# A Mamba-2 scan on one core: running sums spread by DMA, and its diagonal part in two halves of TensorE's columns

## The chip, the core and the metric

The kernel runs on one core of one Trainium2 chip. The metric is the time on the device, in microseconds (us). Three executions before the change took 2249.43 to 2251.53 us, median 2250.75 us.

## What is computed

A decoder trunk of two layers over 512 tokens of width 1024, float32. Each layer is half a SwiGLU feed-forward block, a token mixer, and another half block, all with RMS norms and a modulation from a conditioning vector. The mixer of the first layer is Mamba-2; only that part is touched. After an input projection, a causal convolution over four tokens and a SiLU, it scans 32 heads of 64 features in 8 groups of 4 heads, in 4 chunks of 128 tokens:

```python
X = (x * dt[..., None]).reshape(b, nc, CHUNK, g, r, p)
a_cs = jnp.cumsum(a, axis=-1)                       # a = dt * A, by chunk
seg = a_cs[..., :, None] - a_cs[..., None, :]
Lmat = jnp.exp(jnp.where(causal, seg, -jnp.inf))
CB = jnp.einsum("bclgn,bcsgn->bcgls", Cc, Bc)
y_diag = jnp.einsum("bcgrls,bcsgrp->bclgrp", CB[:, :, :, None] * Lmat, X)
decay_to_end = jnp.exp(a_cs[..., -1:] - a_cs)
chunk_states = jnp.einsum("bclgn,bcgrl,bclgrp->bcgrpn", Bc, decay_to_end, X)
# state <- state * exp(a_cs[..., -1]) + chunk_states, from chunk to chunk
y_off = jnp.einsum("bclgn,bcgrpn,bcgrl->bclgrp", Cc, prev, jnp.exp(a_cs))
```

Then y + D * x is gated with silu(z), normalized over each group's 256 features, and projected out.

## The kernel before

All activations stand transposed, features on the 128 partitions and the 512 tokens along the free axis. The weights come as a stream of slabs of 128 x 1024 (512 KB), issued by SP into a ring of four. For each slab ACT makes a rounded copy (`prep_hi`, L226), DVE the remainder (`prep_lo`, L231), and TensorE uses it as 8 tiles with three matmuls each (`use_slab`, L236 to L238), which gives float32 accuracy out of the faster float32r form. Every engine has its own instruction list in a fixed order, and semaphores join them.

The mixer (`ssm_tensor`, `ssm_scalar`, `ssm_vector`) begins with the first four slabs of group 0, a small product for dt, and a chain of small DVE operations that makes dt and a for each token. Then a loop runs over the groups, two per turn, the last two written out. A group uses six slabs: two for its gate z (0 and 1), and four (2 to 5) for the next group's x (two tiles), B and C. ACT copies each of these four out of its bank with the first tap (`conv_scalar`, L764), DVE adds the other three (`conv_vector`, L773), ACT takes the SiLU (L779). The four chunks of the group's own scan lie between the slabs:

- `scan_a_tensor`: transposes of x and B (L649, L650), the product C·B (L651), and four float32r matmuls of 512 columns (L655) that add up `ta_hi` and `ta_lo` (a times a triangle, made by `decays` on DVE, L932) in two ways: the sums between two tokens, and those from the chunk's start. ACT takes Exp of both banks (`scan`, L817 and L820).
- `mix` on DVE: x times dt into `x_pad`, in which each head's 64 columns stand beside 64 zeros; x times its decay to the chunk's end (L947); the masked C·B (L950); `el` times that (L953); and the decays from the start times C (L958).
- `scan_b_tensor`: per pair of heads two matmuls of `x_pad` and two of the padded state into one bank (L667, L671), and the chunk's new state (L675). `carry` brings the state on (L971, L973).

At the group's end DVE adds D * x and multiplies by silu(z) (L996, L1000), ACT squares both tiles (L842), TensorE sums the squares over the partitions with ones (L734), ACT makes the inverse root (L847, L850), and DVE and ACT scale the result and split it into `y_hi` and `y_lo` (L1007, L853, L1012). The convolution of the next group's fourth tile follows slab 5. In the last group two half products of the output projection stand in the place of the missing slabs.

Of the kernel before, what the change touches and what calls it, by code (L numbers as in the profile page):

```python
# [25 lines left out]
P = 128  # L26
D = 1024
T = 512
DT = D // P
# [64 lines left out]
def trunk(nc, w_stream, w_mod, w_dt, x_in, c_in, cols_in, ssm_cols_in, ssm_rows_in, att_rows_in, out):  # L94
    ctx = ExitStack()
    with ctx:  # L96
# [39 lines left out]
        with ExitStack() as s:  # L136
# [12 lines left out]
            ta_hi = sb(s, "ta_hi", [P, HPG, P], F32R)  # L149
            ta_lo = sb(s, "ta_lo", [P, HPG, P], F32R)  # L150
            el = sb(s, "el", [P, HPG, P])
            x_pad = sb(s, "x_pad", [P, 2, 2, P])
            state = sb(s, "state", [P, 2, 2, P])
# [3 lines left out]
            after_r = sb(s, "after_r", [P, P], F32R)  # L157
            ones_r = sb(s, "ones_r", [P, P], F32R)
# [5 lines left out]
            a_hi_tok = sb(s, "a_hi_tok", [P, NCH, HEADS], F32R)  # L164
            a_lo_tok = sb(s, "a_lo_tok", [P, NCH, HEADS], F32R)
            ssm_cols = sb(s, "ssm_cols", [P, NSSM])
            chunk_dec = sb(s, "chunk_dec", [P, HPG])
            ee = sumsq[:, :].rearrange("p (h l) -> p h l", h=HPG)
# [412 lines left out]
        def ffn_vector(dve, k, n0, g, st, mod0, cols_before, halved=False, last=False):  # L581
# [50 lines left out]
        ta_ready, turned, seg_ready, sum_ready = sem("ta_ready"), sem("turned"), sem("seg_ready"), sem("sum_ready")  # L632
        el_ready, ee_ready = sem("el_ready"), sem("ee_ready")
        cd_ready = sem("cd_ready")
        g_ready, mixed, y_done, st_done, state_ready = (
            sem("g_ready"), sem("mixed"), sem("y_done"), sem("st_done"), sem("state_ready"))
        gate_step, gsq_ready, gstat_done, grs_step = (
            sem("gate_step"), sem("gsq_ready"), sem("gstat_done"), sem("grs_step"))
# [3 lines left out]
        chunk = [slice(c * P, (c + 1) * P) for c in range(NCH)]  # L642

        def scan_a_tensor(pe, g, pp, c):

            if c == 0:
                pe.wait_ge(silu_x, 4 * g + 4)
            for i in range(2):
                nc.tensor.transpose(bank[4][:, i * P:(i + 1) * P], xs[:, pp, i, chunk[c]], ident[:, :])  # L649
            nc.tensor.transpose(bank[4][:, 2 * P:3 * P], bc[:, pp, 0, chunk[c]], ident[:, :])  # L650
            nc.tensor.matmul(cb, bc[:, pp, 0, chunk[c]], bc[:, pp, 1, chunk[c]], start=True, stop=True).then_inc(turned, 1)  # L651
            pe.wait_ge(ta_ready, 4 * g + c + 1)
            for n, (tri, ready) in enumerate(((after_r, seg_ready), (ones_r, sum_ready))):
                for part in (ta_hi, ta_lo):
                    mm = nc.tensor.matmul(bank[5 + n][:, :], tri[:, :], part[:, :, :].rearrange("p h l -> p (h l)"),  # L655
                                          start=(part is ta_hi), stop=(part is ta_lo))
                mm.then_inc(ready, 1)

        def scan_b_tensor(pe, g, c):
# [13 lines left out]
            mm.then_inc(y_done, 1)  # L673
            if c < NCH - 1:
                nc.tensor.matmul(bank[7][:, 0:HPG * HDIM], b_tok[:, :], x_dec[:, :, :].rearrange("p h d -> p (h d)"),  # L675
                                 start=True, stop=True).then_inc(st_done, 1)

        def ssm_tensor(pe):
# [15 lines left out]
            for c in range(NCH):  # L694
# [5 lines left out]
            pe.wait_ge(soft_dve, SOFT_A + 1)  # L700
            nc.tensor.matmul(bank[5][:, 0:NCH * HEADS], after[:, :], a_tok[:, :, :].rearrange("p c h -> p (c h)"),
                             start=True, stop=True).then_inc(dec_done, 1)

            def group(i, pp, last=False):
                g = 2 * i + pp
                b4 = n4 + 1 + 3 * i

                def slab(s):
                    if s < 2:
# [5 lines left out]
                    use_slab(pe, b4, 6 * pp + s, bank[s % 2][:, :], h_hi, h_lo)  # L715

                slab(0)
                scan_a_tensor(pe, g, pp, 0)
                slab(1)
                for c in range(NCH):  # L720
                    if c and not last:
                        slab(c + 1)
                    if c in (1, 2) and last:
                        pe.wait_ge(z_read, 2 * g + c)
                        pe.wait_ge(y_lo_ready, ONE + 8)
                        use_slab(pe, b4, 6 * pp + c + 1, bank[c - 1][:, :], y_hi, y_lo, 0, 8, 16)
                    scan_b_tensor(pe, g, c)
# [9 lines left out]
            with pe.Fori(0, GROUPS // 2 - 1) as i:  # L737
                group(i, 0)
                group(i, 1)
            group(GROUPS // 2 - 1, 0)  # L740
            group(GROUPS // 2 - 1, 1, last=True)

            for j in range(2):
                use_slab(pe, S_OUT // 4, 2 + j, bank[j][:, :], y_hi, y_lo, 8, 8, 16,
                         lambda f: pe.wait_ge(y_lo_ready, ONE + f + 1))
            for j in range(2, DT - 1):
                pe.wait_ge(x_ready, x_before(2) + j - 1)
# [838 lines left out]
```

## Time and profile before

| | |
|---|---|
| median of three runs | 2250.75 us |
| the profiled execution | 2249.22 us |
| its span, first to last instruction | 2247.3 us |
| TensorE matmul rows busy | 2152.0 us (96%) |
| VectorE busy | 1235.4 us (55%) |
| ScalarE busy | 848.4 us (38%) |
| mean granted TensorE clock | 0.987 of full speed |

A busy TensorE row is pipelined, so its share is not its share of the peak; a cost is better read from the distance between two starts. A float32 matmul leaves two records, a float32r one leaves one. Times in the views are counted from the span's start; brackets give the idle time before a row and what ended it. The mixer runs from about 404 to 900 us.

### The profile page before, as it was taken

The numbers are of one execution on the slowest core, as the hardware profiler recorded it, in microseconds if no ns is written. First come the engines' busy times: TensorE is split into PE (matmuls) and PEld (weight loads), VectorE is DVE, ScalarE is ACT, GpSimd is POOL, SyncE is SP. The second block draws the span as 40 slices with busy tenths as digits, with TensorE's granted clock in tenths as the row PEclk, the third lists the DMA queues.
The fourth block names the chain that finished last, engine by engine and source line by source line (L and its number), as shares of the span: only waits on it lengthen the run. The fifth ranks groups of instructions, "written<-read, shape, count | busy, mean of one in ns | idle before, by whom it ended". The sixth has DMA issues, their size and how long they took to land. (4 is left out here: it accounts for less than half of the span.)

```text
span 2247.3 us, 28900 instructions
## 1 busy us (share of the span) xinstructions
PE 2152.0 (96%) x10542; PEld 1807.0 (80%) x10542; DVE 1235.4 (55%) x2024; ACT 848.4 (38%) x1235; POOL 9.2 (0%) x30
## 2 busy tenths in 40 slices
PE   4999999899999999899999989999998899999998
PEld 2888888788888878788888878888887778888887
DVE  6555466778887763655556653333345765333323
ACT  4333322554445542422222344443134645322212
POOL 0000000000000000000000000000010000000000
PEclk8999999999999999999999999999999999999999
DMA  7555576112211113455547522223322012223231
GB/s 296 202 191 194 176 249 236 63 57 85 66 65 65 57 57 106 150 186 199 199 173 251 181 75 93 93 93 103 113 94 66 1 47 85 93 93 101 96 112 66
DMA packets 77528, 276.80 MB, mean 123 GB/s; under 512 B 8592, under 2 KB 11152, under 8 KB 77328
## 3 DMA queue, kind: packets, MB, share of 16 engines
q1 hardware_dynamic: 77456, 275.81, 35.7%
q8 instruction: 49, 0.80, 0.2%
q14 instruction: 23, 0.19, 0.0%
HBM read 273.68 MB, written 2.10 MB: 123 GB/s over the span
## 5 line engine op out<-in xcount | busy, mean ns | idle before, releaser
L236 PE MATMUL bank<-h_hi,w_hi_sb 128*128 128x512 f32 (+1 forms) x1984 | 757.6, 382 | 41.4 <-DVE h_lo L369 27.6
L237 PE MATMUL bank<-h_lo,w_hi_sb 128*128 128x512 f32 (+1 forms) x1984 | 749.0, 378 | 0.0
L238 PE MATMUL bank<-h_hi,w_lo_sb 128*128 128x512 f32 (+1 forms) x1984 | 748.5, 377 | 0.0
L231 DVE TENSOR_TENSOR w_lo_sb<-raw,w_hi_sb 128x1024 fp32r<-128x1024 f32 x356 | 419.9, 1197 | 124.9 <-ACT w_hi_sb L226 120.7
L236 PEld LDWEIGHTS bank<-h_hi,w_hi_sb 128*128 128x128 f32 x1984 | 376.1, 190 | 119.5 <-issue 21.5
L237 PEld LDWEIGHTS bank<-h_lo,w_hi_sb 128*128 128x128 f32 x1984 | 376.3, 190 | 69.0 <-issue 1.7
L238 PEld LDWEIGHTS bank<-h_hi,w_lo_sb 128*128 128x128 f32 x1984 | 376.1, 190 | 68.5
L226 ACT ACTIVATE w_hi_sb<-raw 128x1024 fp32r<-128x1024 f32 x356 | 352.7, 1031 | 86.7 <-PE bank L238 85.9
L236 PE MATMUL bank<-a_hi,w_hi_sb 128*128 128x512 f32 (+1 forms) x792 | 290.1, 366 | 0.0
L237 PE MATMUL bank<-a_lo,w_hi_sb 128*128 128x512 f32 (+1 forms) x792 | 289.4, 365 | 0.0
L238 PE MATMUL bank<-a_hi,w_lo_sb 128*128 128x512 f32 (+1 forms) x792 | 289.4, 365 | 0.0
L601 DVE TENSOR_TENSOR tmp<-tmp,bank 128x512 f32<-128x512 f32 x88 | 60.5, 688 | 413.5 <-ACT tmp L564 236.4
L564 ACT ACTIVATE tmp<-bank 128x512 f32<-128x512 f32 x88 | 52.6, 598 | 433.9 <-PE bank L238 433.7
L306 DVE SCALAR_TENSOR_TENSOR mod_raw<-mod_raw,c_row 128x1024 f32<-128x1024 f32 x144 | 175.6, 1220 | 33.3 <-DMA mod_raw<-w_mod 32.1
L237 PEld LDWEIGHTS bank<-a_lo,w_hi_sb 128*128 128x128 f32 x792 | 149.4, 189 | 24.3
L236 PEld LDWEIGHTS bank<-a_hi,w_hi_sb 128*128 128x128 f32 x792 | 149.4, 189 | 24.2
L238 PEld LDWEIGHTS bank<-a_hi,w_lo_sb 128*128 128x128 f32 x792 | 149.4, 189 | 24.0
L323 ACT ACTIVATE tmp<-x_trunk 128x512 f32<-128x512 f32 x42 | 26.6, 633 | 334.0 <-DVE x_trunk L501 286.8
L604 DVE TENSOR_TENSOR a_lo<-tmp,a_hi 128x512 f32 (+1 forms) x88 | 60.9, 693 | 79.2 <-ACT a_hi L566 79.2
L501 DVE SCALAR_TENSOR_TENSOR x_trunk<-bank,gate_col,x_trunk 128x512 f32<-128x512 f32 x28 | 21.0, 750 | 132.3 <-PE bank L238 132.3
L566 ACT ACTIVATE a_hi<-tmp 128x512 f32 (+1 forms) x88 | 55.6, 632 | 98.6 <-DVE tmp L601 98.6
L376 DVE SCALAR_TENSOR_TENSOR tmp<-x_trunk,scale_col,rstd 128x256 f32<-128x256 f32 (+1 forms) x96 | 50.1, 532 | 34.1 <-issue 16.7
(200 smaller groups left out, 1880.7 us busy)
## 6 DMA issues: line engine op xcount, KB each, us to landing
raw<-w_stream SPq DMA_DIRECT2D x356, 512.0 KB, 4.4
mod_raw<-w_mod SPq DMA_DIRECT2D x144, 512.0 KB, 4.4
first_mod<-w_mod SPq DMA_DIRECT2D x16, 512.0 KB, 14.5
x_trunk<-x_in SPq DMA_DIRECT2D x1, 2048.0 KB, 10.5
trunk_out<-x_trunk SPq DMA_DIRECT2D x2, 512.0 KB, 3.0
trunk_out<-x_trunk SPq DMA_DIRECT2D x4, 256.0 KB, 2.1
c_row<-c_in SPq DMA_DIRECT2D x1, 512.0 KB, 4.2
att_rows<-att_rows_in SPq DMA_DIRECT2D x1, 136.0 KB, 4.5
```

The source lines that it names most:

```text
L226: nc.scalar.activation(w_hi_sb[:, s, 0:width], raw[:, s, 0:width], ACT.Copy).then_inc(w_hi, 1)
L231: nc.vector.tensor_tensor(w_lo_sb[:, s, 0:width], raw[:, s, 0:width], w_hi_sb[:, s, 0:width], ALU.subtract).then_inc(w_lo, 1)
L236: nc.tensor.matmul(ps, s_hi, m_hi, start=start, stop=False)
L237: nc.tensor.matmul(ps, s_hi, m_lo, start=False, stop=False)
L238: return nc.tensor.matmul(ps, s_lo, m_hi, start=False, stop=stop)
L306: nc.vector.scalar_tensor_tensor(w, w, 1.0, c_row[:, :], ALU.mult, ALU.mult, accum_out=to).then_inc(mod_step, 1)
L323: nc.scalar.activation(tmp[:, 0, :], x[:, j, :], ACT.Square).then_inc(sq_ready, 1)
L376: nc.vector.scalar_tensor_tensor(tmp[:, j % 2, at], x[:, j, at], scale_col[:, j:j + 1], rstd[:, at], ALU.mult, ALU.mult).then_inc(t_ready, 1)
L564: nc.scalar.activation(tmp[:, 0, :], bank[2 * u][:, :], ACT.Silu).then_inc(silu_done, 1)
L566: nc.scalar.activation(a_hi[:, f, :], tmp[:, 1, :], ACT.Copy).then_inc(a_hi_ready, 1)
L601: nc.vector.tensor_tensor(tmp[:, 1, :], tmp[:, 0, :], bank[2 * u + 1][:, :], ALU.mult).then_inc(a_ready, 1)
L604: nc.vector.tensor_tensor(a_lo[:, f, :], tmp[:, 1, :], a_hi[:, f, :], ALU.subtract).then_inc(a_lo_ready, 1)
```

## The change

- The running sums of a are made once, before group 0: three float32 matmuls (`sum_decays`, inside slab 0) give the decay to the end, the sums from the start, and sums counted from the chunk's middle (`from_mid`). The last two are transposed inside slab 1 (`turn_sums`), copied by ACT (one with Exp), stored to two small tensors in HBM, and read back with each row spread over the partitions: `load_sums` (one DMA per group, 1 MB) and `load_decays` (six per group, 64 KB each), all issued on ACT.
- `scan` on ACT makes `el` from them: four Relu with the token's own sum as bias, and one Exp. The matmuls L655, `decays` on DVE and the second Exp are gone.
- The diagonal part is one matmul per head of 64 stationary columns into one half of the bank's partitions. The state's part has two matmuls per chunk in a bank of its own, and DVE multiplies it by the loaded decays and adds it (`gather`). ACT puts D * x there first (`skip`).
- The two tiles' squares are one ACT operation; DVE adds their halves (`gsum_ready`), and the statistics need one matmul.
- All groups are written out. In the last one, four half products of the output projection stand among the scan instead of two, and `w_out`'s order in the stream follows.

```diff
             for i in range(2):
                 nc.tensor.transpose(bank[4][:, i * P:(i + 1) * P], xs[:, pp, i, chunk[c]], ident[:, :])
-            nc.tensor.transpose(bank[4][:, 2 * P:3 * P], bc[:, pp, 0, chunk[c]], ident[:, :])
+            if c < NCH - 1:
+                nc.tensor.transpose(bank[4][:, 2 * P:3 * P], bc[:, pp, 0, chunk[c]], ident[:, :])
...
-            pe.wait_ge(ta_ready, 4 * g + c + 1)
-            for n, (tri, ready) in enumerate(((after_r, seg_ready), (ones_r, sum_ready))):
-                for part in (ta_hi, ta_lo):
-                    mm = nc.tensor.matmul(bank[5 + n][:, :], tri[:, :], part[:, :, :].rearrange("p h l -> p (h l)"),
-                                          start=(part is ta_hi), stop=(part is ta_lo))
-                mm.then_inc(ready, 1)
...
             if c:
                 pe.wait_ge(state_ready, 3 * g + c)
+                for pair in range(2):
+                    nc.tensor.matmul(bank[5][:, chunk[pair]], state[:, pair, :], bc[:, pp, 1, chunk[c]],
+                                     start=True, stop=True)
             for pair in range(2):
-                ps = bank[2 + pair][:, chunk[c]]
                 for r in range(2):
-                    mm = nc.tensor.matmul(ps, x_pad[:, r, pair, :], el[:, 2 * pair + r, :],
-                                          start=(r == 0), stop=(c == 0 and r == 1))
-                if c:
-                    for r in range(2):
-                        mm = nc.tensor.matmul(ps, state[:, r, pair, :], ee[:, 2 * pair + r, :],
-                                              start=False, stop=(r == 1))
+                    mm = nc.tensor.matmul(y_bank(c, pair)[r * HDIM:(r + 1) * HDIM, :], x_dt[:, 2 * pair + r, :],
+                                          el[:, c % 2, 2 * pair + r, :], start=True, stop=True)
...
+            def sum_decays(k):
+                if k == 4:
+                    pe.wait_ge(soft_dve, SOFT_A + 1)
+                    a = a_tok[:, :, :].rearrange("p c h -> p (c h)")
+                    nc.tensor.matmul(bank[5][:, 0:NCH * HEADS], after[:, :], a, start=True, stop=True)
+                    nc.tensor.matmul(bank[6][:, 0:P], upto[:, :], a, start=True, stop=True)
+                    pe.wait_ge(from_mid_ready, 1)
+                    nc.tensor.matmul(bank[6][:, P:2 * P], from_mid[:, :], a, start=True, stop=True).then_inc(dec_done, 1)
...
-                for t in range(2):
-                    pe.wait_ge(gsq_ready, 2 * g + t + 1)
-                    mm = nc.tensor.matmul(bank[7][:, :], ones[:, :], zs[:, t, :], start=(t == 0), stop=(t == 1))
-                mm.then_inc(gstat_done, 1)
+                else:
+                    use_slab(pe, S_OUT // 4, 2, bank[4][:, :], y_hi, y_lo, 0, 8, 16)
+                pe.wait_ge(gsum_ready, g + 1)
+                nc.tensor.matmul(bank[7][:, :], ones[:, :], zs[:, 0, :], start=True, stop=True).then_inc(gstat_done, 1)
+                if last:
+                    use_slab(pe, S_OUT // 4, 3, bank[6][:, :], y_hi, y_lo, 0, 8, 16)
...
+        def load_sums(act, g):
+            act.dma_start(sums[:, :, :, :].rearrange("p c h l -> p c (h l)"),
+                          sums_rows[:, g, :].partition_broadcast(P)).then_inc(sums_loaded, 16)
+
+        def load_decays(act, g):
+            for r in range(2):
+                for c in range(1, NCH):
+                    act.dma_start(decays[r * HDIM:(r + 1) * HDIM, c - 1, :, :],
+                                  decay_rows[c, g, :, r, :].partition_broadcast(HDIM)).then_inc(decays_loaded, 16)
...
                 if not last:
                     silu_tiles(act, g + 1, 1 - pp, range(2))
-                for t in range(2):
-                    act.wait_ge(gate_step, 4 * g + 2 * t + 2)
-                    nc.scalar.activation(zs[:, t, :], tmp[:, t, :], ACT.Square).then_inc(gsq_ready, 1)
+                act.wait_ge(gate_ready, g + 1)
+                nc.scalar.activation(zs[:, :, :], tmp[:, :, :], ACT.Square).then_inc(gsq_ready, 1)
                 if not last:
+                    load_decays(act, g + 1)
                     conv_scalar(act, g + 1, 1 - pp, 3, used + 6, bank[1][:, :])
...
+                def gather(c):
+                    t = tmp[:, :, chunk[c]]
+                    if c == 0:
+                        dve.wait_ge(xd_ready, 2 * g + 2)
+                    dve.wait_ge(y_done, 4 * g + c + 1)
+                    nc.vector.tensor_tensor(t, t, y_bank(c), ALU.add).then_inc(y_step, 1)
+                    if c:
+                        d = decays[:, c - 1, :, :]
+                        dve.wait_ge(decays_loaded, 96 * (g + 1))
+                        nc.vector.tensor_tensor(d, d, bank[5][:, 0:2 * P].rearrange("p (q l) -> p q l", q=2),
+                                                ALU.mult).then_inc(y_step, 1)
+                        dve.wait_ge(y_step, 10 * g + 3 * c)
+                        nc.vector.tensor_tensor(t, t, d, ALU.add).then_inc(y_step, 1)
...
                 if not last:
                     conv_vector(dve, g + 1, 1 - pp, 3, bank[1])
-                    decays(g + 1, 0)
+                dve.wait_ge(gsq_ready, g + 1)
+                nc.vector.tensor_tensor(zs[:, 0, :], zs[:, 0, :], zs[:, 1, :], ALU.add).then_inc(gsum_ready, 1)
```

VectorE at the end of a group, before (bank0 and bank1 hold the next group's B and C out of slabs 4 and 5):

```order
L773 SCALAR_TENSOR_TENSOR bc<-bank0,ssm_cols,bc 128x509 [waits conv_step]
L996 SCALAR_TENSOR_TENSOR tmp<-xs,ssm_cols,bank2 128x512 [waits y_lo_ready,silu_z,y_done]
L1000 TENSOR_TENSOR tmp<-tmp,zs 128x512 [waits gate_step]
L996 SCALAR_TENSOR_TENSOR tmp<-xs,ssm_cols,bank3 128x512
L1000 TENSOR_TENSOR tmp<-tmp,zs 128x512 [waits gate_step]
L773 SCALAR_TENSOR_TENSOR bc<-bank1,ssm_cols,bc 128x511 [waits conv_init]
```

and now:

```order
L802 SCALAR_TENSOR_TENSOR bc<-bank0,ssm_cols,bc 128x509 [waits conv_step]
L1039 TENSOR_TENSOR tmp<-tmp,bank3 128x2x128 [waits y_done]
L1043 TENSOR_TENSOR decays<-decays,bank5 128x256 [waits decays_loaded]
L1046 TENSOR_TENSOR tmp<-tmp,decays 128x2x128 [waits y_step]
L1064 TENSOR_TENSOR tmp<-tmp,zs 128x1024 [waits y_step,silu_z]
L802 SCALAR_TENSOR_TENSOR bc<-bank1,ssm_cols,bc 128x511 [waits conv_init]
L802 SCALAR_TENSOR_TENSOR bc<-bank1,ssm_cols,bc 128x510 [waits conv_step]
L802 SCALAR_TENSOR_TENSOR bc<-bank1,ssm_cols,bc 128x509 [waits conv_step]
L1068 TENSOR_TENSOR zs<-zs 128x512 [waits gsq_ready]
```

The addition of the squares (L1068), which releases the statistics matmul, stands behind the convolution that reads slab 5.

ScalarE at the same place, before:

```order
L837 ACTIVATE zs<-zs 128x512 [waits z_read] x2
L779 ACTIVATE xs<-xs 128x512 [waits conv_step] x2
L842 ACTIVATE zs<-tmp 128x512 [waits gate_step] x2
L764 ACTIVATE bc<-bank1,ssm_cols 128x512 [waits slab_used]
L779 ACTIVATE bc<-bc 128x512 [waits conv_step] x2
```

and now:

```order
L811 DMA sums<-sums_rows 128x4x512 [waits el_ready]
L902 ACT_TABLE_LOAD
L902 ACTIVATE zs<-zs 128x512 [waits z_read] x2
L808 ACTIVATE xs<-xs 128x512 [waits conv_step] x2
L906 ACTIVATE zs<-tmp 128x1024 [waits gate_ready]
L817 DMA decays<-decay_rows 64x2x128 x6
L793 ACTIVATE bc<-bank1,ssm_cols 128x512 [waits slab_used]
```

Six DMA issues came between the square and the copy of slab 5's result, and one ahead of the table load.

ScalarE before the first chunk of group 0, now (before, the four SiLU and the Exp of `dd_tok` were all that stood between the copies out of the banks and group 0):

```order
L836 ACTIVATE dd_tok<-bank5 128x128 [waits dec_done]
L839 ACTIVATE tmp<-bank6 128x128 [waits sums_turned]
L840 ACTIVATE tmp<-bank6 128x128
L842 DMA sums_rows<-tmp 128x128 [waits rows_ready]
L843 DMA decay_rows<-tmp 128x128
L808 ACT_TABLE_LOAD
L808 ACTIVATE xs<-xs 128x512 [waits conv_step] x2
L808 ACTIVATE bc<-bc 128x512 [waits conv_step] x2
L811 DMA sums<-sums_rows 128x4x512 [waits rows_stored]
L817 DMA decays<-decay_rows 64x2x128 x6
L859 ACTIVATE zs<-bank0 128x512 [waits gstat_done,slab_used]
L868 ACTIVATE el<-sums,acs 128x128 [waits sums_loaded]
```

The way through HBM stands between the transposed sums and the first `el`.

## Rows read from the trace of the kernel before

**Rows 1.** Busy time by stretch: us, PE, PEld, DVE, ACT, POOL, clock, DMA, GB/s.
```profile
546.00:594.30 48.30, 48.25 (x248) 40.14 (x247) 38.69 (x78) 25.15 (x36) 0.00 (x0) 1.00 0.20 65
1312.50:1317.50 5.00, 4.66 (x11) 3.65 (x12) 4.89 (x6) 3.21 (x3) 0.00 (x0) 0.50 0.65 214
```
**Rows 2.** Timeline of PE, first products of groups 0 and 7: start, us, what.
```profile
456.91 1.05 PE L667 MATMUL bank<-el,x_pad 128*128 128x128 f32 x8
...
794.07 1.05 PE L667 MATMUL bank<-el,x_pad 128*128 128x128 f32 x8
```
**Rows 3.** Timeline of PE, one middle step, from chunk's products to next slab.
```profile
561.59 0.60 PE L667 MATMUL bank<-el,x_pad 128*128 128x128 f32 x4
...
563.80 0.38 PE L649 MATMUL bank<-ident,xs 128*128 128x128 f32 x2
...
564.27 0.48 PE L655 MATMUL bank<-ta_hi,after_r 128*128 128x512 f32 x1
...
565.27 0.39 PE L236 MATMUL bank<-h_hi,w_hi_sb 128*128 128x512 f32 x1
```
**Rows 4.** Timeline of PE, the same group's last products and its statistics.
```profile
579.86 0.60 PE L667 MATMUL bank<-el,x_pad 128*128 128x128 f32 x4
...
587.11 1.88 PE L734 MATMUL bank<-zs,ones 128*128 128x512 f32 x4
588.42 0.80 PE L236 MATMUL bank<-h_hi,w_hi_sb 128*128 128x512 f32 x1
```
**Rows 5.** Timeline of PE, at the first matmul of dt (32 stationary columns).
```profile
425.29 0.28 PE L238 MATMUL bank<-h_hi,w_lo_sb 128*128 128x256 f32 x1
425.41 0.39 PE L236 MATMUL bank<-h_hi,wdt_hi 128*32 128x512 f32 x1
```
**Rows 6.** Timeline of ACT, the conv copy of tile 2 in that group.
```profile
580.20 0.78 ACT L764 ACTIVATE bc<-bank,ssm_cols 128x512 f32<-128x512 f32 x1 [4.02 <-PE bank L238]
```
**Rows 7.** Timeline of DVE in the same group.
```profile
578.18 1.22 DVE L231 TENSOR_TENSOR w_lo_sb<-raw,w_hi_sb 128x1024 fp32r<-128x1024 f32 x1
...
581.13 0.75 DVE L773 SCALAR_TENSOR_TENSOR bc<-bank,ssm_cols,bc 128x511 f32<-128x511 f32 x1 [1.73 <-ACT bc L764]
582.03 1.64 DVE L773 SCALAR_TENSOR_TENSOR bc<-bank,ssm_cols,bc 128x510 f32<-128x510 f32 x2 [0.15 <-DVE bc L773]
```
**Rows 8.** Timeline of SP's queue, two issues in a row.
```profile
404.01 0.43 SPq L1362 DMA_DIRECT2D wdt<-w_dt  x1
404.49 0.43 SPq L1363 DMA_DIRECT2D ssm_rows<-ssm_rows_in  x1
```
**Rows 9.** Timeline of PE, the first matmul after a long wait in another stage.
```profile
1312.84 0.79 PE L236 MATMUL bank<-h_hi,w_hi_sb 128*128 128x512 f32 x1 [7.40 <-DVE w_lo_sb L231]
```
**Rows 10.** Timeline of PE, from the end of dt to slab 0 of group 0.
```profile
439.56 0.49 PE L701 MATMUL bank<-a_tok,after 128*128 128x128 f32 x2 [1.40 <-DVE a_tok L911]
...
442.01 0.79 PE L236 MATMUL bank<-h_hi,w_hi_sb 128*128 128x512 f32 x1 [1.97 <-DVE bc L773]
```
**Rows 11.** Timeline of ACT at the same place.
```profile
439.30 1.28 ACT L779 ACT_TABLE_LOAD   x1
440.59 1.15 ACT L779 ACTIVATE xs<-xs 128x512 f32<-128x512 f32 x2
```
**Rows 12.** The page's part 6, DMA issues: KB each, median us from issue to landing.
```profile
raw<-w_stream SPq DMA_DIRECT2D x356, 512.0 KB, 4.4
...
x_trunk<-x_in SPq DMA_DIRECT2D x1, 2048.0 KB, 10.5
...
att_rows<-att_rows_in SPq DMA_DIRECT2D x1, 136.0 KB, 4.5
```
**Rows 13.** Timeline of PE in the last group.
```profile
817.58 0.71 PE L667 MATMUL bank<-el,x_pad 128*128 128x128 f32 x4 [2.25 <-DVE sumsq L958]
...
821.86 3.46 PE L734 MATMUL bank<-zs,ones 128*128 128x512 f32 x4 [2.23 <-ACT zs L842]
...
830.22 0.50 PE L236 MATMUL bank<-y_hi,w_hi_sb 128*128 128x512 f32 x1 [0.40 <-DVE y_lo L1012]
```

More of the change, by code:

```diff
@@ L148, in trunk @@
                 after = sb(r, "after", [P, P])
[L149 to L153, printed above, removed]
+                from_mid = sb(r, "from_mid", [P, P])
+            x_dt = sb(s, "x_dt", [P, HPG, HDIM])
+            el = sb(s, "el", [P, 2, HPG, P])
+            state = sb(s, "state", [P, 2, P])
+            sums = sb(s, "sums", [P, NCH, HPG, P])
+            decays = sb(s, "decays", [P, NCH - 1, 2, P])
             gm_t = sb(s, "gm_t", [P, P])
@@ L698, in ssm_tensor, with turn_sums, group, slab @@
             use_pair_half(pe, n4, 2, bank[2:4], h_hi, h_lo, 1)
[L700 to L709, printed above, removed]
+            def sum_decays(k):
[6 more added lines that the diff above has]
+                    nc.tensor.matmul(bank[6][:, P:2 * P], from_mid[:, :], a, start=True, stop=True).then_inc(dec_done, 1)
+            def turn_sums(k):
+                if k == 1:
+                    pe.wait_ge(acs_ready, 1)
+                    nc.tensor.transpose(bank[6][:, 2 * P:3 * P], acs[:, :], ident[:, :])
+                    nc.tensor.transpose(bank[6][:, 3 * P:4 * P], cd_all[:, :], ident[:, :]).then_inc(sums_turned, 1)
+                if k == 7:
+                    pe.wait_ge(ends_ready, 1)
+                    nc.tensor.matmul(bank[5][:, P:2 * P], ones[:, :], gm_t[:, :], start=True,
+                                     stop=True).then_inc(ends_spread, 1)
+            def group(g):
+                pp = g % 2
+                last = g == last_group
+                def slab(s, ready=None):
+                    if g == 0 and s < 2:
+                        pe.wait_ge(conv_step, 3 * (s + 1))
+                    elif s < 2:
                         pe.wait_ge(conv_step, 3 * (4 * g + 3 + s))
@@ L832, in group @@
                     if s == 1:
-                        prep_hi(act, b4, 6 * pp + 2)
-                        prep_hi(act, b4, 6 * pp + 3)
+                        prep_hi(act, n4, l0 + 2)
+                        prep_hi(act, n4, l0 + 3)
+                        skip()
+                if not last:
+                    act.wait_ge(el_ready, 4 * g + 4)
+                    load_sums(act, g + 1)
                 for t in range(2):
@@ L853, in group @@
                     nc.scalar.activation(y_hi[:, 2 * g + t, :], tmp[:, t, :], ACT.Copy).then_inc(y_hi_ready, 1)
[L855 to L866 removed]
+            for g in range(GROUPS):
+                group(g)
+            for j in range(DT):
+                for l in ((6 + j,) if j < 4 else (2 * j + 2, 2 * j + 3)):
+                    prep_hi(act, S_OUT // 4, l)
                 if j < DT - 1:
@@ L1013, in group @@
                                             ALU.subtract).then_inc(y_lo_ready, 1)
-            decays(0, 0)
-            with dve.Fori(0, GROUPS // 2 - 1) as i:
-                group(i, 0)
-                group(i, 1)
-            group(GROUPS // 2 - 1, 0)
-            group(GROUPS // 2 - 1, 1, last=True)
+            for g in range(GROUPS):
+                group(g)
             dve.wait_ge(y_lo_ready, ONE + 16)
```

249 lines of the change are left out of this document (129 added, 120 removed).

## The prediction

> **What bounds the kernel now.** The page's first part comes first: TensorE's matmul row is busy 96% of the span, as the table above has it, so time is gained where TensorE's own work shrinks, or lost where it is made to wait. The stretch view then shows the scan: in one group's 48.3 us PE is busy 48.25, DVE 38.69 and ACT 25.15, with the granted clock at 1.00 (the first row of [rows 1]). Matmuls are pipelined, so I cost them by the distance between starts. From the first scan matmul of group 0 (456.91) to that of group 7 (794.07) there are seven groups: 337.16 / 7 = 48.17 us each [rows 2]. In one middle step [rows 3] the products take 2.21 (561.59 to 563.80): x_pad's for two pairs of heads, the state's for two, and the new state, five parts with the same number of columns, 0.44 each. Transposes and C·B take 0.47 (to 564.27), the running-sum matmuls 1.00 (to 565.27). Their four matmuls of 512 columns and a slab's follow each other alike: a slab is 24 of 0.227, 5.44 us. The wait brackets of PE's timeline give the rest: the scan's ends cost waits, its inside none.
>
> **TensorE's work per group.** Removed: the running-sum matmuls, 4 x 1.00; half of the state products in three chunks, 3 x 0.44 = 1.33; the transpose of B in the last chunk, 0.11; one of two statistics matmuls. Three of that line's four records lie between 587.11 and 588.42 [rows 4], so a record is 0.437 and a matmul (two) 0.87. With 4.00 the sum is 6.3 us, and 48.17 - 6.3 = 41.85 if TensorE never waits.
>
> The diagonal part keeps its four matmuls of 128 columns, now with 64 stationary columns. I cost them as before, 0.89 a chunk. The nearest row is the first dt matmul with 32 stationary columns [rows 5]: 0.39 long like one with 128 (565.27, [rows 3]), and started 0.12 after its predecessor of 256 columns, so a narrow tile is neither quicker nor shows a pause. The bounds: if the two halves run side by side, -0.45 a chunk; if each change of shape drains, a matmul's 0.39 less its 0.23, 0.16 twice, +0.3 a chunk. The Trainium skill, TensorEngine Tiling, Key Properties, states both: tiles work independently, and a change of tiling mode drains TensorE; rows of this case show neither.
>
> **The end of a group: a new wait.** The statistics matmul now waits for gsum, and on VectorE gsum stands behind the conv of tile 3, which reads the result of slab 5. TensorE has nothing queued but that matmul, so from slab 5's end it waits for ACT's conv copy, three DVE conv steps and gsum. Before, ACT's squares alone released it. The walk, from the start of the last chunk's products (579.86, [rows 4]):
> - conv copy of tile 2 ends 1.12 later (580.20 + 0.78), its DVE conv at 3.81 (581.13, then 582.03 + 1.64) [rows 6, 7].
> - The last gather: three 256-element operations at half of a conv step's 0.75 [rows 7], 1.1: 4.9. The gate over 1024 elements as the 1024-wide subtraction, 1.22 [rows 7]: 6.1. The square over 1024 as two Silu of 512 [rows 11], 1.15: 7.3.
> - Six DMA issues now stand on ACT ahead of the conv copy of tile 3. No row shows an issue on ACT. SP's rows are nearest: two issues start 0.48 apart and last 0.43 each [rows 8]. I take 0.45, the length and a little of the gap: 2.7, so 10.0. The bounds are 0 and 0.48. The Trainium skill, DMA: Bandwidth & Descriptors, Anatomy of one DMA, has about 50 ns for a sequencer's dispatch of the GpSimd path; SP's rows here are over eight times that, and by 50 ns the sum below would be near no change.
> - Copy 0.78, the handover 0.15, conv 2.54: 13.5. gsum over 512 elements as a conv step, 0.75 [rows 7]: 14.2.
>
> TensorE itself reaches that wait at 0.45 + 0.89 + 5.44 + 0.1 = 6.9. So it stands still 7.3 us. After such a gap it restarts at half clock: after 7.40 us idle (1312.84) a matmul of 512 takes 0.79 [rows 9], and the next 5 us hold 11 of them in 4.66, 0.42 each, with 0.50 granted (the second row of [rows 1]). Ten such matmuls lose 0.2 each, 2.1 us. A group is then 41.85 + 7.3 + 2.1 = 51.25, **3.1 us more than before, x 7 = +21.6** (group 7 has no tile to convolve for a next group).
>
> The groups are now written out instead of looped over. I cost that at nothing: the out projection is written out already, with a slab's spacing.
>
> The inside of the group stays covered. From the start of a middle chunk's products DVE needs 3.8 (conv), 0.9 (state), 1.1 (gather) and 1.7 (mix), 7.5 in all; TensorE takes 2.23 + 5.44 = 7.67. ACT's four Relu and one Exp (some 1.5) fit, now that they wait for no matmul. If DVE were dearer by 0.3 there, the chunks would be its own. gather also takes decays: its loads have a whole group's time. The next group's sums are issued at about 1.2 and read after the next slab 0, near 23: 1 MB has 21 us.
>
> **The start.** Before, PE idles 1.40 and 1.97 around one matmul, and the first slab (442.01, a matmul of 0.79) runs slow [rows 10]; B0, the first products, come at 456.91. Now slab 0 follows at about 438.0 (the work before ends at 439.56 - 1.40) with three 0.22 matmuls inside: 444.1. Slab 1, with three more: about 450.0, and the transposes end at 450.5. But B0 needs the sums: two transposes at 445.0, copy and Exp of 128 columns, half a 512-wide Silu's 0.58, 0.3 each, 445.8; two DMA issues, 446.7; table load 1.28 and four Silu 2.4 (two take 1.15), 450.4 [rows 11]; the 1 MB broadcast, between 4.4 (512 KB) and 10.5 (2 MB) [rows 12], about 6.4: 456.8; four Relu of 128 columns, between a quarter and a half of a Silu each, 0.9; table load 1.28, Exp 0.6, product with the handover 0.8: 460.4. B0 is 3.5 late and the 10 us gap costs the clock 2.1: **+5.6**. The two row stores of 64 KB (512 KB of loads take 4.4) are hidden under table load and Silus; without those they would show. What speaks for a slower broadcast: 136 KB of att_rows, spread over the partitions, took 4.5, as long as 512 KB of a slab [rows 12]. At about 2.5 us per 136 KB (4.5 less the 2 that any transfer might take) the sums would land after 19 us, 13 later.
>
> **The end.** Before, from 794.07 the three slabs W0, W1, W2 end at 831.7 (830.22 and six matmuls) [rows 13]: 37.6, of which 16.3 are slabs and 21.3 scan work and waits (2.25, 2.23, 0.40) with a statistics matmul at half clock (3.46 shown). Now: 1.8 + 2.23 + 2.12 for the first three chunks, a wait for the last mix (DVE needs 1.6 + 0.9 + 1.1 + 1.3 = 4.9 from the third chunk's start, PE is done at 2.1) of 2.8, then 1.33 and 0.87, some 0.4 of pipeline starts: 11.6. W2 and W3 cover gate and norm. **-9.7**.
>
> **Sum.** +21.6 + 5.6 - 9.7 = +17.5. The profiled execution took 2249.2 us (its span 2247.3), 1.5 under the median 2250.75 of the three runs; I keep to it: 2249.2 + 17.5 = **2267 us**. About 0.2%, 4.5 us, is what a measurement can tell from no change here, 2246.2 to 2255.2.
>
> **Rivals.**
> - *DMA issues hold ACT little.* Place: the six issues ahead of the conv copy. 45 issues (6 x 7 and three at the start) at 0.45 are 20 us of the sum. Under 0.05 us each the kernel is not slower, under 0.15 it is within 0.2%. At nil: 2267 - 20 = **2247**; the gap is still 4.6, long enough for the half clock. For it: no row of an issue on ACT. Against it: SP's rows.
> - *Column halves run side by side.* Of -0.45 a chunk only the first counts fully and the third about 0.35, since DVE (7.5) is as long as PE in the middle: 0.8 x 8 = 6.4, **2261**. With the rival above, **2240**.
> - *Drains, or a slow broadcast*: 32 x 0.3 = +10, **2277**; sums 13 us later, **2280**.
> - *The gaps don't lower the clock*: -2.1 x 8 = -17, **2250**. The gap of 7.40 [rows 9] and the slow slab after 1.97 [rows 10] speak against it.
> - *The new wait is not met* and the change gives what it takes away: 2267 - 7 x 9.4 = **2201**. The order of DVE's rows at the group's end speaks against it.
>
> **Chances.** Forecast (2262 to 2273) 0.45; halves side by side 0.15; drains or slow broadcast 0.12; cheap issues 0.14, half of it below 2246.2; halves and cheap issues 0.05; no lowered clock 0.06; wait not met 0.03. Faster: 0.07 + 0.05 + 0.03 = 0.15. Same: 0.07 + 0.06 = 0.13. Slower: 0.72. The range 2245 to 2281 leaves out the cases at 2240 and 2201 and the tails of the others.
>
> **What would show it.** PE idle before the statistics matmul 7 times, some 7 us each, put down to DVE's gsum; half-clock slabs after each; groups 51 us apart; ACT's conv copy of tile 3 late by its DMA issues, whose length its queue rows give; B0 near 460; no 2.2 us gaps in the last group. Wrong would be: gaps under 5 us, groups under 48.2 apart, or idle before the products of the middle chunks (DVE bound).

## The result, and the profile after

| | before | after |
|---|---|---|
| median | 2251.14 us (4 runs, 2249.43 to 2253.35) | 2269.30 us (4 runs, 2267.06 to 2269.49) |
| the profiled execution, its span | 2249.22, 2247.3 us | 2269.26, 2267.2 us |
| mean granted TensorE clock | 0.987 | 0.971 |

The changed kernel takes 1.0078 times as long (95% interval 1.006 to 1.0095), 18 us more by the medians. The forecast was 2267, between 2245 and 2281.

The page's first part, after: TensorE has 32 us less of busy rows than before, and the span is 20 us longer. What it gained in work it lost, and more, in standing still and in a lower clock.

```profile
PE 2119.9 (94%) x10302; PEld 1766.9 (78%) x10302; DVE 1185.8 (52%) x1859; ACT 880.9 (39%) x1338; POOL 9.2 (0%) x30
```

The stretch view over one group of the changed kernel, and over the 9.5 us around a group's end (columns as in [rows 1]). A group is now 50.97 us with TensorE busy for 44.30 of them, where it was 48.25 of 48.30; VectorE fell from 38.69 to 32.57. At the group's end the granted clock is 0.64, and 0.50 in the 5.3 us from the statistics on (half of full speed, 1.2 of 2.4 GHz).

```profile
515.09:566.06 50.97, 44.30 (x216) 35.01 (x215) 32.57 (x57) 29.14 (x49) 0.00 (x0) 0.93 0.32 91
```
```profile
598.50:608.00 9.50, 6.00 (x13) 4.13 (x14) 4.06 (x6) 5.97 (x8) 0.00 (x0) 0.64 0.23 35
602.00:607.30 5.30, 5.30 (x11) 3.52 (x12) 0.52 (x1) 3.90 (x5) 0.00 (x0) 0.50 0.00 0
```

TensorE's timeline, after: the first products of groups 0 and 7 (they answer to [rows 2]), with a middle chunk ([rows 3]) and a group's end ([rows 4]) between them.

```profile
461.59 1.12 PE L676 MATMUL bank<-el,x_dt 128*64 128x128 f32 x8 [10.46 <-DVE el L1013]
...
573.23 0.60 PE L672 MATMUL bank<-bc,state 128*128 128x128 f32 x4
573.76 0.66 PE L676 MATMUL bank<-el,x_dt 128*64 128x128 f32 x8
574.35 0.70 PE L680 MATMUL bank<-x_dec,b_tok 128*128 128x256 f32 x2
574.88 0.38 PE L661 MATMUL bank<-ident,xs 128*128 128x128 f32 x2
...
588.49 0.60 PE L672 MATMUL bank<-bc,state 128*128 128x128 f32 x4
...
602.00 2.08 PE L762 MATMUL bank<-zs,ones 128*128 128x512 f32 x2 [6.64 <-DVE zs L1068]
...
821.84 0.66 PE L676 MATMUL bank<-el,x_dt 128*64 128x128 f32 x8
...
841.47 0.71 PE L672 MATMUL bank<-bc,state 128*128 128x128 f32 x4 [2.52 <-DVE el L1013]
```

Read from these rows:

| term | forecast | measured |
|---|---|---|
| start: first products of group 0 | +3.5, and 2.1 of clock behind it | 461.59 - 456.91 = +4.7 |
| seven groups, first products to first products | +21.6 (and the 2.1) | 360.25 - 337.16 = +23.1 |
| the rest, from group 7's first products to the end of the span | -9.7 | 1445.36 - 1453.23 = -7.9 |
| sum, in the spans | +17.5 | +19.9 |

Of the -7.9, -8.7 is reached at the first trunk update of the next stage (916.59, before 897.52); the other 0.8 lies in the remaining 1350 us and was not pursued.

ScalarE and VectorE at that group's end show who makes TensorE wait. ACTq is ScalarE's queue of DMA issues: six of them last 3.88 us, and they begin together with the square (594.30 and 594.29), not behind it. The conv copy of slab 5's result starts only at 598.22, right behind the last issue (598.18); its bracket says `issue`, which means that ScalarE waited for nothing else that the profile shows. That the issues are the cause is shown by the second and third runs below.

```profile
594.29 1.06 ACT L906 ACTIVATE zs<-tmp 128x1024 f32<-128x1024 f32 x1 [1.32 <-DVE tmp L1064]
594.30 3.88 ACTq L817 DMA_DIRECT2D decays<-decay_rows  x6
598.22 0.78 ACT L793 ACTIVATE bc<-bank,ssm_cols 128x512 f32<-128x512 f32 x1 [2.87 <-issue]
```

```profile
589.50 2.31 DVE L802 SCALAR_TENSOR_TENSOR bc<-bank,ssm_cols,bc 128x511 f32<-128x511 f32 x3 [0.95 <-ACT bc L793]
...
593.03 1.22 DVE L1064 TENSOR_TENSOR tmp<-tmp,zs 128x1024 f32<-128x1024 f32 x1
599.03 2.31 DVE L802 SCALAR_TENSOR_TENSOR bc<-bank,ssm_cols,bc 128x511 f32<-128x511 f32 x3 [4.78 <-ACT bc L793]
601.27 0.68 DVE L1068 TENSOR_TENSOR zs<-zs 128x512 f32<-128x512 f32 x1
```

The addition of the squares (601.27) stands right behind the convolution: VectorE had been free from 594.25 to 599.03, with the squares ready at 595.35.

### The profile page after: what moved, and what is told of

The parts are those of the page before. It is cut to its first block and busy times, and to the rows that moved or that the text cites. A ratio compares the mean times of both kernels' runs of the same rounds, so it can differ in the third digit from the quotient of the medians.

```text
span 2267.2 us, 27865 instructions
## 1 busy us (share of the span) xinstructions
PE 2119.9 (94%) x10302; PEld 1766.9 (78%) x10302; DVE 1185.8 (52%) x1859; ACT 880.9 (39%) x1338; POOL 9.2 (0%) x30
## 5 line engine op out<-in xcount | busy, mean ns | idle before, releaser
L233 PE MATMUL bank<-h_hi,w_hi_sb 128*128 128x512 f32 (+1 forms) x1984 | 768.0, 387 | 40.7 <-DVE h_lo L366 27.5
```

The source lines that it names most:

```text
L233: nc.tensor.matmul(ps, s_hi, m_hi, start=start, stop=False)
```

## Experiments

Each is an edit of the changed kernel; its median of 2269.3 is what the times are held against, and the ratio is to the kernel before.

### 1. The sum ahead of the convolution

```diff
-                if not last:
-                    conv_vector(dve, g + 1, 1 - pp, 3, bank[1])
                 dve.wait_ge(gsq_ready, g + 1)
                 nc.vector.tensor_tensor(zs[:, 0, :], zs[:, 0, :], zs[:, 1, :], ALU.add).then_inc(gsum_ready, 1)
+                if not last:
+                    conv_vector(dve, g + 1, 1 - pp, 3, bank[1])
```

> VectorE adds the halves of the squares before the convolution of tile 3 instead of behind it; nothing else changes. Theory (the statistics matmul waits only for VectorE's order): in the changed kernel the last chunk's products start at 588.49, the square ends at 595.35, TensorE is free at 595.4; with the sum 0.69 behind the square the matmul starts about 596.1, a gap of 0.75 instead of 6.6. But the next products then come to wait for ScalarE: issues to 598.2, copy, convolution and SiLU of tile 3 to 602, inverse root and y_hi some 6.8 to 609, gate copy, el and its product to 611.5, while TensorE has done its two slabs at 608. So a gap of about 3.4 with half clock stands before the first chunk: group 48.3 instead of 51.0, 7 x -2.7 = -19, about 2250 us. Rival A (nothing takes the wait's place): group 43, 2213. Rival B (the gap has another cause than the order on VectorE, such as ScalarE's square or slab 5): the gap stays over 5, 2265 or more.

Measured: 2233.3 us, 0.9924 (0.9907 to 0.994). TensorE's timeline of this kernel:

```profile
555.12 0.66 PE L676 MATMUL bank<-el,x_dt 128*64 128x128 f32 x8 [2.47 <-DVE el L1013]
562.81 0.66 PE L676 MATMUL bank<-el,x_dt 128*64 128x128 f32 x8
...
585.20 1.13 PE L762 MATMUL bank<-zs,ones 128*128 128x512 f32 x2 [0.78 <-DVE zs L1066]
...
600.32 0.66 PE L676 MATMUL bank<-el,x_dt 128*64 128x128 f32 x8 [2.47 <-DVE el L1013]
609.61 0.66 PE L676 MATMUL bank<-el,x_dt 128*64 128x128 f32 x8
```

The gap before the statistics is 0.78, as the theory had it, and they run at full pace (1.13 instead of 2.08); rival B falls. A new wait did appear before the first chunk, for `el`, but of 2.47 instead of 3.4; so rival A falls too. Only every other of these gaps was followed by slow matmuls: from the first to the second chunk it is 9.29 from 600.32, but 7.69 from 555.12. So groups of 45.2 and 46.8 take turns, and the gain is 36 us, not 19.

### 2. The decays' issues behind the conv copy

```diff
-                    load_decays(act, g + 1)
                     conv_scalar(act, g + 1, 1 - pp, 3, used + 6, bank[1][:, :])
+                    load_decays(act, g + 1)
```

> ScalarE issues the six loads of decays behind the conv copy of tile 3 instead of ahead of it. Theory (the six issues, 3.9 us in the changed kernel's queue row, hold the copy from 595.35 to 598.22): the copy starts 2.85 earlier, so the gap falls from 6.65 to 3.8, still long enough for the half clock: 7 x -2.85 = -20, about 2249 us. Rival A (the issues run beside the engine's work, and the copy waits for something else): the gap stays at 6.65, 2269. Rival B (the issues only move: SiLU and inverse root now wait behind them): gap 3.8, but the first products of the next group wait as much, 2262 to 2269.

Measured: 2244.5 us, 0.997 (0.9959 to 0.9982). ScalarE and its queue, then TensorE:

```profile
539.74 1.06 ACT L906 ACTIVATE zs<-tmp 128x1024 f32<-128x1024 f32 x1 [1.33 <-DVE tmp L1064]
540.84 0.78 ACT L793 ACTIVATE bc<-bank,ssm_cols 128x512 f32<-128x512 f32 x1
540.84 3.90 ACTq L817 DMA_DIRECT2D decays<-decay_rows  x6
```
```profile
544.62 1.13 PE L762 MATMUL bank<-zs,ones 128*128 128x512 f32 x2 [3.82 <-DVE zs L1068]
...
591.89 2.08 PE L762 MATMUL bank<-zs,ones 128*128 128x512 f32 x2 [3.82 <-DVE zs L1068]
```

The copy follows the square at once, the issues run beside it, and every gap is 3.82, the theory's figure: the issues cost the wait 2.8 us a group, so both rivals fall. The gain is 25 us instead of 20, because in four of the seven groups the clock falls later and costs less: the statistics take 1.1 to 1.5 instead of 2.08, and from them to the next group's first products it is 14.2 instead of 15.

### 3. Two issues instead of six

```diff
-            for r in range(2):
-                for c in range(1, NCH):
-                    act.dma_start(decays[r * HDIM:(r + 1) * HDIM, c - 1, :, :],
-                                  decay_rows[c, g, :, r, :].partition_broadcast(HDIM)).then_inc(decays_loaded, 16)
+            for r in range(2):
+                act.dma_start(decays[r * HDIM:(r + 1) * HDIM, :, :, :].rearrange("p c q l -> p c (q l)"),
+                              decay_rows[1:NCH, g, r, :].partition_broadcast(HDIM)).then_inc(decays_loaded, 16)
...
```

> The decays of a group come with two DMAs (each with three chunks) instead of six, from a tensor in HBM whose pairs lie side by side; the same bytes, at the same place of ScalarE's queue; one store more at the start. Theory A (an issue costs its 0.65 us whatever it carries): two issues take 1.3, the copy starts about 595.4 to 595.7, gap 3.9, about 2250 us. Theory B (an issue costs by its descriptors, three times as many in each): two issues still take 3.9, the gap stays 6.65, 2269. Half as many pieces per partition could lie between: 2 issues of 1.0 to 1.3, 2250 to 2255.

Measured: 2245.9 us, 0.9981 (0.9971 to 0.9991). Its ACTq row:

```profile
540.11 1.44 ACTq L816 DMA_DIRECT2D decays<-decay_rows  x2
```

Two issues take 1.44, 0.72 each, with three times the bytes in each; six took 0.65 each. The cost goes by the issue, not by the bytes (theory A); what makes an issue dearer or cheaper otherwise was not tried. The gaps are 4.01 to 4.32. The time is 4 us under the expected 2250, as in the second run: in six of the seven groups the statistics take only 1.1 to 1.7.

### 4. Idle work in the gap

```diff
                 if not last:
                     slab(5)
+                    for n in range(7):
+                        nc.tensor.matmul(bank[7][:, :], ones[:, :], xs[:, pp, 0, :], start=True, stop=True)
```

> Behind slab 5 TensorE runs seven matmuls of 512 columns whose result nobody reads (0.87 each, 6.1 us), in the time in which it would wait for the sum. Theory (the gap lowers the granted clock to half, and ten matmuls and the statistics lose 2.1 us by it): the remaining gap is some 0.5, the slab behind it runs at 0.227 a matmul with the clock near 1.00, and each of seven groups is 2.1 shorter: -15, about 2254.5 us. Rival A (the slow first matmuls come from the wait itself, such as weights that must be loaded anew, not from the clock): no change, 2269. Rival B (the extra matmuls end after the sum is ready and only add work): 2269 to 2275.

Measured: 2250.95 us, 1.0002 (0.9993 to 1.0012). TensorE's timeline, and the 9.5 us around that group's end:

```profile
591.08 6.17 PE L760 MATMUL bank<-xs,ones 128*128 128x512 f32 x14
597.88 1.12 PE L764 MATMUL bank<-zs,ones 128*128 128x512 f32 x2 [0.63 <-DVE zs L1070]
```
```profile
594.50:604.00 9.50, 8.87 (x32) 5.69 (x31) 4.94 (x8) 6.68 (x9) 0.00 (x0) 1.00 0.25 38
```

43 us of matmuls that nobody reads make the kernel 18 us faster. The granted clock around the group's end is 1.00 instead of 0.64, and a group is 48.5 instead of 51.1. The filling takes away the wait and the low clock together, so by itself it doesn't tell them apart; the granted clock does. The slow matmuls of the changed kernel start 0.43 apart (604.30, 604.73) at a granted 0.50, twice the 0.23 of a slab at 1.00. So they are the clock's, and the clock is worth 2.5 us a group, a little over the 2.1 forecast. Both rivals fall.

### 5, 6 and 9. What the column halves do

In the changed kernel the eight records of a chunk's diagonal part start within 0.59 us (573.76 to 574.35), where they were costed at 0.89, and the parts beside them take 0.53 instead of 0.44. Three edits ask why:

```diff
-            for pair in range(2):
-                for r in range(2):
+            for r in range(2):
+                for pair in range(2):
```

> The four matmuls of the diagonal part in another order: both heads that go to the first half of the bank's partitions, then both of the second half, instead of the halves in turn. In the changed kernel the eight records of a chunk start within 0.59 us (573.76 to 574.35), 0.074 each, where eight of 128 stationary columns took 0.89 before. Theory (matmuls in the two halves run side by side, neighbours in the same half don't): the eight take about 0.8 now, 0.2 to 0.3 more in each of 32 chunks, 6 to 10 us: 2275 to 2279. Rival (a matmul with 64 stationary columns is quicker by itself): 0.59 stays, 2269.

```diff
-                    mm = nc.tensor.matmul(y_bank(c, pair)[r * HDIM:(r + 1) * HDIM, :], x_dt[:, 2 * pair + r, :],
-                                          el[:, c % 2, 2 * pair + r, :], start=True, stop=True)
+                    mm = nc.tensor.matmul(y_bank(c, pair), x_pad[:, r, pair, :],
+                                          el[:, c % 2, 2 * pair + r, :], start=(r == 0), stop=(r == 1))
...
```

> The halves alone undone: the diagonal part again with the zero-padded 128-column tiles of the kernel before (two VectorE operations write them in place of one), added up in the bank; all else as in the changed kernel. Theory (halves side by side save 0.30 a chunk and cost the neighbours, state products and new state, 0.09 each): the diagonal part takes 0.89 again and the neighbours 0.44; a group gains 0.2 in its first, 0.12 in its two middle and 0.2 in its last chunk, 0.66: 8 x 0.66 = +5, about 2274.5. Rival A (halves change nothing that counts, since VectorE sets the pace of the middle chunks): 2269. Rival B (the change of shape costs more than the halves save): under 2267.

```diff
-                    mm = nc.tensor.matmul(y_bank(c, pair)[r * HDIM:(r + 1) * HDIM, :], x_dt[:, 2 * pair + r, :],
+                    mm = nc.tensor.matmul(y_bank(c, pair)[0:HDIM, :], x_dt[:, 2 * pair + r, :],
```

> All four heads of the diagonal part go to the first half of the bank's partitions (the second head of a pair overwrites the first, and the upper half keeps what it held: the second head's share of the diagonal part lands in the wrong place). No two neighbours are in different halves any more. Theory A (the eight records are short because the two halves run beside each other, whatever the order): without a second half they take 0.89 again, 0.30 more in each of 32 chunks, the neighbours as they are. Theory B (a matmul with 64 stationary columns is shorter by itself): 0.59 stays, and the time too, 2268 to 2269.

Measured: halves apart 2268.2 us (1.0085, 1.0068 to 1.0102), padded tiles 2268.4 (1.0084, 1.0067 to 1.01), one half 2268.9 (a single execution). None differs from the changed kernel by more than the runs scatter. TensorE's timelines of one middle chunk, in this order:

```profile
572.76 0.66 PE L676 MATMUL bank<-el,x_dt 128*64 128x128 f32 x8
573.36 0.70 PE L680 MATMUL bank<-x_dec,b_tok 128*128 128x256 f32 x2
```
```profile
572.03 0.60 PE L672 MATMUL bank<-bc,state 128*128 128x128 f32 x4
572.48 1.06 PE L676 MATMUL bank<-el,x_pad 128*128 128x128 f32 x8
573.37 0.60 PE L680 MATMUL bank<-x_dec,b_tok 128*128 128x256 f32 x2
573.80 0.38 PE L661 MATMUL bank<-ident,xs 128*128 128x128 f32 x2
```
```profile
552.27 2.08 PE L762 MATMUL bank<-zs,ones 128*128 128x512 f32 x2 [6.25 <-DVE zs L1068]
553.36 1.42 PE L233 MATMUL bank<-h_hi,w_hi_sb 128*128 128x512 f32 x1
554.57 0.63 PE L234 MATMUL bank<-h_lo,w_hi_sb 128*128 128x512 f32 x1
...
555.33 0.40 PE L233 MATMUL bank<-h_hi,w_hi_sb 128*128 128x512 f32 x1
...
574.38 1.09 PE L676 MATMUL bank<-el,x_dt 128*64 128x128 f32 x8
575.39 0.70 PE L680 MATMUL bank<-x_dec,b_tok 128*128 128x256 f32 x2
```

The diagonal part takes 0.60 in either order, 0.89 (572.48 to 573.37) with padded tiles, and 1.01 (574.38 to 575.39) with one half. Why it is shorter is seen in stretches of 0.05 us at the start of that part, in the changed kernel, the fifth and the ninth run (L676 alone; the first bracket counts TensorE's records):

```profile
573.75:573.80 0.05, 0.04 (x2) 0.04 (x2) 1.00 0.20 82
```
```profile
572.75:572.80 0.05, 0.04 (x2) 0.04 (x2) 1.00 0.59 246
```
```profile
574.36:574.41 0.05, 0.03 (x1) 0.04 (x1) 1.00 1.00 410
```

With both halves two records start together, in either order; with one half they start singly. So the halves do run side by side, and it does not need neighbours in different halves: the theory's claim on the order falls with the fifth run, and its rival (shorter by itself) with the ninth. There the two heads of a pair also write the same places, but its records follow each other by 0.11 as with padded tiles, so this is not what makes it longer. The parts beside it are 0.45 and 0.43 with padded tiles, so the halves cost each of them 0.09. The ninth run pays that too, with nothing side by side: its new state's part takes 0.54 (575.39 to 575.93). In total a middle chunk gains 0.12 by the halves.

That none of this reached the time has its reason in the ninth run's rows. TensorE's work per group is 1.3 longer up to the last chunk there. The last chunk's extra 0.4 goes into the wait, which falls from 6.65 to 6.25. And the slow stretch behind the gap ends 3.1 us after the statistics began (555.33 less 552.27), after three matmuls of the slab that take longer to the next start than 0.23; in the changed kernel seven to nine do, and the stretch ends after 4.8 to 5.7. From the statistics to the next group's first products it is 14.0 instead of 15.0. The sixth run is alike: three to eight slow matmuls behind waits of 6.6, and 14.0 to 14.8. The clock gave back what the halves had saved; why it returns sooner there was not tried. The sixth run's time is that of its rival A, but not for its reason: its middle chunks follow each other by 7.79 instead of 7.69, so VectorE does not set their pace.

### 7. The first sums in four pieces

On top of the merged decays of the third run:

```diff
         def load_sums(act, g):
+            if g == 0:
+                for c in range(NCH):
+                    act.dma_start(sums[:, c, :, :].rearrange("p h l -> p (h l)"),
+                                  sums_rows[c, 0, :].partition_broadcast(P)).then_inc(first_sums[c], 16)
+                return
...
```

> On top of the merged decays (2245.9 us, first products at 461.73): the sums of group 0 come with four DMAs, one per chunk (256 KB each), the first chunk first, each with its own semaphore, instead of one of 1 MB that took 9.4 us. Theory (the first products wait for the whole 1 MB, and its time goes by its bytes): chunk 0 lands some 4 us after its issue at 448.2, the issues of the others and of the decays end about 452, Relu, table load and Exp 3.2, product 0.8: first products at 456 to 457, 5 earlier: about 2241. Rival A (the four share the DMA engines and land together): no change, 2246. Rival B (the issues themselves hold ScalarE as long as the transfer did): 2244 to 2246.

Measured: 2241.3 us, 0.9963 (0.9949 to 0.9977), 4.6 less than with merged decays alone. TensorE's and ScalarE's timelines:

```profile
457.24 1.12 PE L677 MATMUL bank<-el,x_dt 128*64 128x128 f32 x8 [5.40 <-DVE el L1023]
```
```profile
450.65 1.93 ACTq L822 DMA_DIRECT2D decays<-decay_rows  x2
...
453.18 1.26 ACT L878 ACTIVATE el<-sums,acs 128x128 f32<-128x128 f32 x4
```

The first products come at 457.24 instead of 461.73. The Relu (453.18) have no bracket, so no wait for the sums; what holds them now are the issues up to 452.58 and a copy behind them. Both rivals fall: the whole megabyte was what the first products had waited for.

### 8 and 10. All three together

> The sum ahead of tile 3's convolution, the decays merged and issued behind the conv copy, and the first sums split. Theory (with the copy 2.85 earlier and 1.4 instead of 3.9 us of issues, ScalarE reaches the inverse root 2.5 earlier than in the first experiment, so the 2.46 us before the first chunk vanish too, and with both gaps the half clock): a group takes 42.2 + 0.8 = 43.0 to 43.5: 2269.3 - 7 x 8 - 5 = 2208, between 2204 and 2216. Rival (ScalarE's chain from the statistics to el still ends last, at the pace of the first experiment, or VectorE's 7.5 us per middle chunk shows now): 2225 to 2230.

Measured: 2204.4 us, 0.9805 (0.9789 to 0.9821): 65 us less than the changed kernel and 45 less than the one before. TensorE's timeline:

```profile
545.99 0.66 PE L677 MATMUL bank<-el,x_dt 128*64 128x128 f32 x8
...
576.06 1.13 PE L763 MATMUL bank<-zs,ones 128*128 128x512 f32 x2 [0.78 <-DVE zs L1076]
...
588.64 0.66 PE L677 MATMUL bank<-el,x_dt 128*64 128x128 f32 x8
```

A group is 42.65, its only wait the 0.78 before the statistics. That leaves 41.87 for TensorE's own work, the forecast's 41.85, though partly by luck (see below). With the padded tiles in this kernel:

> The kernel with the sum ahead, the merged decays behind the copy and the first sums split (2204.4 us, a group 42.65, TensorE waits 0.78 in it), with the diagonal part in zero-padded tiles again. Theory (where TensorE sets the pace through a whole group, the padded tiles' 0.10 more per middle chunk and 0.1 to 0.2 in the first and last show in full): a group 43.05 to 43.3, 8 x 0.4 to 0.65 = 3 to 5 more, 2207.5 to 2209.5. Rival (what the halves save is given back elsewhere, as in the changed kernel, where undoing them left 2268.4 against 2269.3): 2203.5 to 2205.

Measured: 2205.6 us, 0.9798 (0.9782 to 0.9815). A group is 0.31 longer, from statistics to statistics:

```profile
532.96 1.13 PE L763 MATMUL bank<-zs,ones 128*128 128x512 f32 x2 [0.69 <-DVE zs L1082]
...
575.92 1.12 PE L763 MATMUL bank<-zs,ones 128*128 128x512 f32 x2 [0.69 <-DVE zs L1082]
```

42.96 against 42.65. Seven groups make 2.2 us; the first products come 0.6 earlier, and 1.2 are left between the medians, within the intervals. So this run is inconclusive in its time, which lies between the ranges of theory and rival; by its rows the halves are worth 0.31 us a group where TensorE sets the pace.

## Why the prediction was right

**The new wait.** TensorE stood still before the statistics seven times, 6.64 to 6.67 us, put down to the addition of the squares; the forecast had 7.3. Runs 1 and 2 show both halves of the cause: VectorE's order (6.64 to 0.78 without it) and ScalarE's issues (2.8 of it). The walk, from the last chunk's products at 588.49:

| point | forecast | measured |
|---|---|---|
| conv of tile 2 done | 3.8 | 3.3 |
| last gather | 4.9 | 4.4 |
| gate | 6.1 | 5.8 |
| square | 7.3 | 6.9 |
| conv copy of tile 3 starts | 10.0 | 9.7 |
| sum done, statistics start | 14.2 | 13.5 |
| TensorE at the wait | 6.9 | 6.9 |

A group came to 51.1 for the forecast 51.25: 41.87 of TensorE's own work, 6.65 of wait for 7.3, and 2.5 of clock for 2.1.

**TensorE's own work** fits partly by luck. With the diagonal part as it was costed (run 10) it is 42.96 - 0.69 = 42.27 a group, 0.4 over the 41.85, and the halves took 0.4 back (0.31 a group in the time, since the wait grew by 0.09). Most of the 0.4 comes from the term "the running-sum matmuls, 4 x 1.00". In the kernel before, the first of those four started 0.32 ahead of the second (564.27, 564.59), where the others are 0.23 apart. That extra 0.09 a chunk, behind the float32 matmuls ahead of it, did not go away with them: the slab's first matmul has it now (575.36 to 575.67).

**The issues** were sized wrongly in two ways that cancel by luck. An issue on ScalarE takes 0.65, not 0.45, and lies outside the bounds 0 to 0.48 that were taken from SP's rows [rows 8]. But the issues begin as the square begins, not behind it, so of 3.88 only 2.83 lie between the square's end and the copy; the forecast had 2.7. The rival that the issues hold ScalarE little falls with runs 2 and 3. The Trainium skill, DMA: Bandwidth & Descriptors, Anatomy of one DMA, gives about 50 ns for the dispatch on GpSimd's path; the 0.65 measured here on ScalarE's queue are more than ten times that, so the figure does not carry over to it.

**The clock** was right: behind each of the seven gaps TensorE's granted clock was 0.50, and filling the gap gave 2.5 us a group for the 2.1 forecast. The rivals "the gaps don't lower the clock" and "the new wait is not met" fall with runs 4 and 1.

**The halves** were the step that failed: "four matmuls of 128 columns, I cost them as before". They take 0.59 a chunk, not 0.89, so the rival "side by side" was right about the mechanism; the neighbours' 0.09 each, the wait and the clock kept its gain out of the time. The Trainium skill, TensorEngine Tiling, Key Properties, had both: tiles work independently (0.59 against 1.01 agrees), and a change of mode drains TensorE. The 0.09 beside each change may be that drain; no run separates it from another cost of the narrow shape. The rival "drains" had 0.3 a chunk more in all, where a middle chunk gained 0.12.

**The start** came out at 461.59 for 460.4, again by errors that nearly cancel. The load of the sums was issued at 448.12, while the first SiLU ran, and not behind all four at 450.4; but it took 9.4 us to 457.52 instead of 6.4, and the four Relu 1.28 instead of 0.9. The rival "a slow broadcast" had 19 us for that load, and falls at that size.

```profile
448.11 0.63 ACT L808 ACTIVATE xs<-xs 128x512 f32<-128x512 f32 x1
448.12 0.38 ACTq L811 DMA_DIRECT2D sums<-sums_rows  x1
...
457.52 1.28 ACT L868 ACTIVATE el<-sums,acs 128x128 f32<-128x128 f32 x4 [2.36 <-DMA sums<-sums_rows]
```

**The end** gave 7.9 for 9.7: the wait for the last `el` is there (2.52 for 2.8), and 0.8 of the difference lies behind the scan.

**Inside the group** the cover held: no wait stands before a middle chunk, and chunks follow each other by 7.69 for 7.67 forecast.

## What to carry to other kernels

An addition that is off TensorE's path costs nothing by its length, but an engine's fixed order puts it behind whatever stands ahead of it: one line moved on VectorE was worth 36 us here, more than the whole change had cost. Price a DMA issue on the engine that issues it, by its own queue's rows, and count issues rather than bytes. And where a wait halves TensorE's clock, shortening work ahead of that wait may not show at all, as the halves did not here; remove the wait first, then the smaller gains count.

## What the runs showed of the hardware that was not expected

- A DMA issue on ScalarE's queue takes 0.65 us for a load of 64 KB over 64 partitions, 0.72 for one of 192 KB, and 0.38 for one of 1 MB over 128 partitions (448.12). Right behind other issues at the start, single loads of 64 KB took 0.66 to 1.44. An issue starts beside the activation ahead of it (594.30 and 594.29), but the activation behind it waits (598.22).
- Four float32 matmuls of 64 stationary and 128 moving columns take 0.59 us in the two halves, 0.60 in the other order, and 1.01 in one half, which is longer than four of 128 padded columns (0.89).
- The stretch at half clock has no fixed length. Behind gaps of 6.6 us seven to nine matmuls of the slab were slow in the changed kernel and three to eight in the sixth run, behind gaps of 6.25 in the ninth run three, and behind gaps of 2.47 in the first run the clock fell in every other group only.
